# A depthwise convolution's running sum: held in PSUM, or in its output tile in SBUF

## The edit

In `conv` the running sum lives in the SBUF tile `y` from the first tap to the last. The taps read it there and write it there. The wait for `mix_drained` goes, since `mx` is no longer written here. Nothing else differs: as many instructions, the same shapes, weights, order and other waits.

```
-            if not first:
-                dve.wait_ge(S["mix_drained"], ti.now)
             for k in range(TAPS):
                 for c in range(CH):
-                    win_, sum_ = a_buf[:, c, k:k + SUP], mx[c // 2][:, (c % 2) * SUP:(c % 2 + 1) * SUP]
+                    win_ = a_buf[:, c, k:k + SUP]
                     if k == 0:
-                        ins = V.tensor_scalar(sum_, win_, wdw[:, c, 0:1], vecT[:, c:c + 1], ALU.mult, ALU.add)
+                        ins = V.tensor_scalar(y[:, c, :], win_, wdw[:, c, 0:1], vecT[:, c:c + 1], ALU.mult, ALU.add)
                     else:
                         dve.wait_ge(S["conv_link"], cv.now - CH + 1)
-                        o = y[:, c, :] if k == TAPS - 1 else sum_
-                        ins = V.scalar_tensor_tensor(o, win_, wdw[:, c, k:k + 1], sum_, ALU.mult, ALU.add)
+                        ins = V.scalar_tensor_tensor(y[:, c, :], win_, wdw[:, c, k:k + 1], y[:, c, :], ALU.mult, ALU.add)
                     ins.then_inc(S["conv_link"], 1)
                     cv.step()
```

## What the kernel has to compute

```
def causal_depthwise_conv(a, prev, w_dw, b_dw):
    full = jnp.concatenate([prev, a], axis=1)      # 30 earlier rows, then the tokens
    y = lax.conv_general_dilated(full, w_dw[:, None, :], ...,   # 31 taps, each channel by itself
                                 feature_group_count=a.shape[-1])
    return y + b_dw, full[:, -CONV_BUF:]
```

## Where the time went without the edit

| what | value |
|---|---|
| median of 3 runs | 3147.33 us (3145.46 to 3156.05) |
| the profiled execution | 3145.46 us, of which the span is 3143.7 us |
| PE busy | 2678.5 us (85%) |
| DVE busy | 1776.5 us (57%) |
| ACT busy | 1060.4 us (34%) |
| POOL busy | 947.0 us (30%) |
| a steady step of the front | about 105.9 us |

### Profiler output for the unedited kernel

The page is one execution under the profiler, slowest core; times in us unless marked ns, Lnnn a source line. Parts: engine busy times, 40 slices in busy tenths (PEclk is TensorE's granted clock), DMA queues, the critical chain, the costliest instruction groups (busy, mean ns, idle before and its releaser), DMA issues.

```text
span 3143.7 us, 56742 instructions
## 1 busy us (share of the span) xinstructions
PE 2678.5 (85%) x11753; PEld 2012.6 (64%) x11754; DVE 1776.5 (57%) x3601; ACT 1060.4 (34%) x2213; POOL 947.0 (30%) x1173
## 2 busy tenths in 40 slices
PE   6898888788879559989999989999999999999940
PEld 1175666566647248767777777777777777777730
DVE  1035887688768642465554565556545553455458
ACT  1022221222111122354443455455434443344411
POOL 0022213442342333232232322332323223223337
PEclk9998999899986679999999999999999999999975
DMA  7861010100102155587766888788867877667665
GB/s 267 308 233 54 27 48 34 54 27 34 41 34 94 33 169 111 138 259 210 230 182 179 226 253 233 234 257 232 251 187 209 231 206 189 185 179 222 154 181 201
DMA packets 255795, 518.50 MB, mean 165 GB/s; under 512 B 18222, under 2 KB 154375, under 8 KB 255588
## 3 DMA queue, kind: packets, MB, share of 16 engines
q1 hardware_dynamic: 199108, 327.34, 30.2%
q0 software_dynamic: 56624, 190.48, 25.6%
HBM read 386.48 MB, written 131.99 MB: 165 GB/s over the span
## 4 chain that ended last, share of the span: by engine, by line
PE 55%; issue 12%; DMA 10%; DVE 9%; POOL 8%; ACT 3%; ACTq 1%; POOLq 1%; DVEq 1%; SPq 0%
PE zb L1468 25%; PE mx L1468 12%; DMA b_xg<-hf_d,b_gidx 5%; DVE mx L906 4%; PE tp L1481 4%; PE zb L1302 4%; POOL list_d L511 4%; PE mx L1324 3%; PE zb L1266 2%; DMA acc_d<-b_ob,b_sidx 2%; DMA b_big<-in_w_ada 2%; PE zb L1417 1%; ACT b_wh L794 1%; PE ly L1512 1%; POOL b_pa L484 1%
## 5 line engine op out<-in xcount | busy, mean ns | idle before, releaser
L1468 PE MATMUL zb<-b_wh,b_xh 128*128 x1448 | 589.4, 407 | 52.6 <-issue 33.7
L595 POOL DMA_INDIRECT acc_d<-b_ob,b_sidx x180 | 309.0, 1717 | 1066.3 <-DVE b_ob L1196 541.7
L1468 PE MATMUL zb<-b_wh,b_xl 128*128 x1448 | 572.5, 395 | 0.0
L1468 PE MATMUL zb<-b_wl,b_xh 128*128 x1448 | 572.0, 395 | 0.0
L1171 DVE TENSOR_TENSOR b_wl<-b_win,b_wh (+1 forms) x780 | 481.2, 686 | 132.7 <-ACT b_wh L794 132.6
L794 ACT CAST b_wh<-b_win (+1 forms) x780 | 419.7, 621 | 151.2 <-issue 69.6
L906 DVE SCALAR_TENSOR_TENSOR mx<-b_a_buf,b_wdw,mx 128x256 f32<-128x256 f32 x928 | 364.2, 482 | 0.0
L1468 PEld LDWEIGHTS zb<-b_wh,b_xh 128*128 128x128 f32 x1448 | 273.4, 189 | 129.8 <-issue 70.2
L1148 DVE SCALAR_TENSOR_TENSOR b_hh<-b_sgx,b_lt,zb 128x256 f32<-128x256 f32 x181 | 86.9, 480 | 470.3 <-ACT b_sgx L779 469.1
L1302 PE MATMUL zb<-b_hT,b_win 128*128 128x256 f32 x1536 | 341.9, 385 | 0.9 <-DVE b_mrow L866 0.8
L1468 PE MATMUL mx<-b_wh,b_hth 128*128 x720 | 302.7, 420 | 36.0 <-issue 34.3
(11 more groups left out here) (243 smaller groups left out, 3111.2 us busy)
## 6 DMA issues: line engine op xcount, KB each, us to landing
b_win<-in_w_gate SPq DMA_DIRECT2D x64, 1024.0 KB, 6.3
b_win<-in_w_up SPq DMA_DIRECT2D x64, 1024.0 KB, 12.4
b_win<-in_w_down SPq DMA_DIRECT2D x64, 1024.0 KB, 14.4
b_big<-in_w_ada SPq DMA_DIRECT2D x12, 2048.0 KB, 8.9
acc_d<-b_x1b SPq DMA_DIRECT2D x1, 9216.0 KB, 35.6
b_xin<-in_x_prompt SPq DMA_DIRECT2D x16, 512.0 KB, 3.2
b_big<-in_w_ada_final SPq DMA_DIRECT2D x4, 2048.0 KB, 8.2
b_xres<-in_x_prompt SPq DMA_DIRECT2D x16, 512.0 KB
```

Source lines behind the costliest of these rows:

```text
L595: G.indirect_dma_start(acc_d, bass.IndirectOffsetOnAxis(ap=sidx[1 - j][:, 0:1], axis=0), ob[1 - j][:], None, compute_op=ALU.add).then_inc( ...
L1468: last = M.matmul(o, lhs, rhs, start=(first and n == 0), stop=(final and n == len(terms) - 1))
```

## A guess before measuring

DVE's convolution was taken to bound each step. Per convolution +6.7 + 0.5 - 0.6 = 6.6 us, seven times 46, plus 2 for PE, sum 48: predicted 3195 us, range 3142 to 3234.

## Measured

The kernel now needs 2.4% more time.

The changed kernel takes 3225.93 us (median of 4 runs, 3223.16 to 3230.88) against 3148.69 for the kernel before: a ratio of 1.0242, 95% interval 1.0226 to 1.0259. It is 77 us slower, inside the range on record, 31 us above the predicted 3195, and 2 us from the price of rival D, 3224.

What follows compares the result with a forecast made beforehand.

Steps and rivals of the forecast that it cites:

- rival D: Convolution window: DVE's next read always wins, POOL's 11.8 us begin at its end; 10 to 12 us a step, 3224; chance 0.07.
- Whose price the convolution is: Steps of 105.85 us: a longer convolution lengthens the step equally; a shorter one pays up to PE's waits, 36.3 us.
- 124 instructions by themselves: Convolution on DVE: SBUF costs as much as PSUM, 0 to +0.01 us an instruction; +0.5 us a convolution taken.
- Tap 0: Convolution's four tensor_scalars: writing SBUF saves 0.1 to 0.2 us each, 0.6 us a convolution.
- Rival C: Convolution: PSUM makes the spacing 0.392 us, so SBUF saves 7.2 us each; 3111 alone, chance 0.07.
- DVE and POOL exclude each other, STT included: Convolution: scalar_tensor_tensors with two SBUF inputs and POOL's instructions exclude each other; without this the toll would be about 0.
- Rival B: Convolution: scalar_tensor_tensor may not take part in the exclusion; no change, -0.1 us a convolution, 3146; chance 0.10.
- POOL gets in between, so the two take turns: Convolution window: POOL goes in between DVE's instructions, delayed about 0.15 to 0.27 us each, 3 to 5 us a window.
- case A: Convolution: POOL and DVE take turns; 4.5 to 12.4 us for each of seven, 3179 to 3234; likeliest, chance 0.70.
- The toll of taking turns: Convolution: POOL's instructions hold DVE up; 6.7 us a convolution, bounds 5.3 and 11.8.
- Step 8: Last convolution: no POOL work in its window, and PE hides the rest; cost 0, window 48.8 us.
- A reading: POOL in the convolution window: idle for 7.0, 2.8 and 2.0 us between the four amuls.

Runs made afterwards that it cites:

- one group in PSUM: Against the kernel before: sum in SBUF, except the fourth channel group, kept in PSUM from tap 0 to tap 29; 3173.15 us, ratio 1.0102 to before.
- the gap: Against the changed kernel: once a tap DVE waits until the instruction right before has completed, not the one four back; 3216.97 us, ratio 1.0229.
- the runs without a pointer: Against the changed kernel, taps 1 to 30: constant 1.0 for the weight read from SBUF, 3179.38 us; or tensor_tensor additions, 3181.43 us.
- four buffers: Against the changed kernel: four sigmoid and value buffers between ScalarE and POOL instead of two; 3224.28 us, ratio 1.0248.

## Afterwards

### Why the prediction was right or wrong

The time lies in the range on record, but the case that the prediction took as likeliest is not the one that happened, and its own figure was 48 us where 77 were measured.

*Whose price the convolution is.* Right. The convolution's window did not change, everything behind it did, and the steps carried the loss one for one.

*124 instructions by themselves.* Right: 0.396 us against 0.392, (0.396 - 0.392) x 119 = 0.5 us a convolution, as taken. Tap 0 gave (1.79 - 1.30) = 0.5 us back, 0.6 taken. Rival C is refuted at its premise: the 0.06 us belong to the scalar pointer. The rule in the Trainium skill, "VectorE: DVE Perf Modes", section on the TRN2 errata, gives an estimate of 0.327 us with the sum in SBUF; the trace says 0.396, so the measurement decides against it for this instruction. Its hit on the row before looks like chance, but no run took the pointer away with the sum in PSUM.

*DVE and POOL exclude each other, STT included.* Right, and shown both ways round: POOL stands in the changed kernel, DVE's instructions grow to 1.0 us with one group in PSUM or with the gap. Rival B is refuted. The rule of "GPSIMD Engine Reference" in the Trainium skill, Specifications (contention with DVE instructions that have two SBUF inputs), is borne out for scalar_tensor_tensor and tensor_tensor alike: amul took up to 31 and 23 us beside them with two SBUF inputs, and 0.73 beside scalar_tensor_tensors with one.

*POOL gets in between, so the two take turns.* This step failed, and with it case A, which I had given 0.70. I inferred it from one row, a DMA_INDIRECT of 1.34 us next to a pair of tensor_tensors. In the unbroken chain, 120 instructions each ready when the last one ends, POOL never got in: not with 0.13 us beyond the elements, not with 0.07 (the runs without a pointer), not with one element. The row may even have been read rightly. It shows the first two instructions behind a pause of DVE, and in the gap kernel POOL does go in there (577.19 and 577.60). It was no evidence for a chain without a pause.

*Case D*, given 0.07, is what happened: POOL's work begins at the convolution's end, and amul holds up ScalarE and PE. Its 11 us a step were 10.0 to 12.0, and its total, 77 us, was measured. The size was partly luck. The terms written down, 0.7 + 0.4 + 0.4 + 7 + 1, come to 9.5 us a step, not to 10 to 12; the 7 of the projection measured 9.2 in the step shown, with TensorE's clock at its lower level behind the stop, a term that the prediction did not have. Nor is this path the only one: with four buffers it is gone, and the time stays, because POOL's backlog of about 11.8 us, which D also names, ends as late. The range held the time because D's price lay inside it, not because the likeliest case was right.

*The toll of taking turns.* Where POOL was let in, it was 5.5 us a convolution with all instructions exposed (the gap), within my 5.3 to 11.8 and under the 6.7 taken; with three in four exposed 3.9 to 4.7.

*Step 8.* Right: no POOL work in its window, the eighth convolution unchanged in length.

*A reading.* The prediction has POOL idle for 7.0, 2.8 and 2.0 us between its four amuls; the timeline of the kernel before has 6.90, 2.60 and 1.82. No term hangs on it.

Open: what let that DMA_INDIRECT pass between two tensor_tensors, if it did. It may be its kind, that the pair has no wait of its own, while each of the convolution's instructions has one that is already met, or the pause ahead of the pair. None was tried by itself. Open too: what it is in a wait or in an instruction that reads PSUM that lets POOL in, also at the places next to it.

### What to carry to other kernels

Moving a chained accumulation from PSUM to SBUF can leave each DVE instruction as fast as it was and still stop GpSimd for the whole chain; so look not at the duration of the changed instructions but at what the neighbour has to do in that window, and who waits for it. If an engine's turn depends on another's gaps, a row that shows them in competition back to back is needed; one row of another kind of instruction is not evidence. Where such a chain must stay in SBUF, one instruction in four that reads PSUM, or one true wait in four, let the neighbour in here, at a price on DVE. And of two delays that run side by side, taking one away paid nothing here.

### What the runs showed that was not expected

- One multiplication on POOL, 0.72 us long by itself, stood for up to 31 us beside a chain of DVE instructions with two SBUF inputs each, and so did one of a single element (29.91 us).
- A scalar pointer into SBUF costs a scalar_tensor_tensor 0.06 us of spacing (0.335 against 0.396 us for 256 elements); PSUM or SBUF for the running sum differ by 0.004.
- One true wait in four instructions lets GpSimd's multiplication in within about 0.3 us, and not only at the wait: it also goes in between instructions that follow each other at the usual spacing.
- Leaving out the sums of taps 1 to 29 made what follows the eighth convolution's start 38 and 45 us shorter, with 176 instead of 180 scatters.
